# Softmax attention in a decoder trunk: weights normalised before they are transposed, value columns held stationary, output produced already transposed

## The edit

1. The softmax weights are divided by their sum while they are still rows: DVE's new `normal(b)` (denominator, reciprocal, and one product over all of `PR[b]`, 128x1024 for b = 0 and 1, 128x2048 for b = 2 and 3) comes between the exponentials and `weights_tp(b, ...)`, which now waits for `nm_ready`. `soft_out` is gone.
2. `weigh(b)` is turned around: the stationary operand is 64 value columns of one key/value head, the moving one is 512 columns of transposed weights (four heads), and the result lies on partitions 0 to 63 or 64 to 127 of one bank. It is 2 products for b = 0 and 1 and 4 for b = 2 and 3, in place of 8 and 16. The result is already transposed, so `out_rows_tp` (four times four transposes) and `OTOK` are gone, and `out_rows` copies straight from `weigh`'s bank.
3. The rows of `OT` then stand in another order, so `b_w_o` is loaded with its rows permuted: each unit by four DMAs of 512 KB onto 64 partitions, in place of one of 2 MB onto 128. `loads(n)` and `uses(n)` count them.
4. The lists are reordered. PE: `query(1, 0)` is whole ahead of the first transposes, the second half of `query(1, 1)` stands ahead of `scores(2)`, `project_out(0, 1, 0)` ahead of `weights_tp(2, 0)`, and `project_out(1, 0, 0)` ahead of `weights_tp(3, ...)`. DVE: `soft_in(3)` is cut in two with `normal(2)` between. PSUM banks are dealt out anew.

```diff
+def loads(n):
+    return 4 if n in (U_O, U_O + 1) else 1
...
-            u += [("c", cols(b_w_o[0], n)) for n in range(2)]
+            u += [("o", b_w_o[0].rearrange("(b s i d) f -> s d b i f", b=2, s=2, i=4)[:, :, :, :, n * FS:(n + 1) * FS])
+                  for n in range(2)]
...
         def load(eng, kind, src, s):
+            if kind == "o":
+                for z in range(2):
+                    for b in range(2):
+                        eng.dma_start(ring[z * HD:(z + 1) * HD, s, 4 * b:4 * b + 4, :], src[z, :, b]
+                                      ).then_inc(slot_full[s], 16)
+                return
...
-                pe.wait_ge(ex_ready, b + 1)
+                pe.wait_ge(nm_ready, b + 1)
...
-                for a in range(8):
-                    par, cc = a // 4, a % 4
-                    g = (4 * hb + cc) // 2
+                for s in range(2):
+                    g = 2 * hb + s
                     for kb in range(n + 1):
-                        m = pe.matmul(bk[AV_BANK[b]][:, a * HD:(a + 1) * HD], PTR[b][:, kb, a, :],
-                                      VT[:, kb, g * HD:(g + 1) * HD], start=kb == 0, stop=kb == n)
+                        heads = PTR[b][:, kb, :, :].rearrange("p (par cc) q -> p cc par q", par=2)[:, 2 * s:2 * s + 2]
+                        m = pe.matmul(bk[AV_BANK[b]][s * HD:(s + 1) * HD, :], VT[:, kb, g * HD:(g + 1) * HD], heads,
+                                      start=kb == 0, stop=kb == n)
...
-            query(1, 0, early)
+            query(1, 0)
             weights_tp(0, 0)
-            query(1, 0, late)
+            query(1, 1, early)
             weigh(0)
             weights_tp(1, 0)
-            query(1, 1, early)
-            weigh(1)
-            pe.wait_ge(av_ready, 1)
+            pe.wait_ge(ot_ready, 1)
             keys_tp(1)
             query_tp(1, 0)
             flip(1, 0)
-            out_rows_tp(0, 0)
-            out_rows_tp(0, 1)
+            query(1, 1, late)
+            weigh(1)
             scores(2)
-            query(1, 1, late)
             project_out(0, 0, 0)
...
+            project_out(0, 1, 0)
             weights_tp(2, 0)
-            project_out(0, 1, 0)
             weights_tp(2, 1)
             project_out(0, 1, 1)
             weigh(2)
+            project_out(1, 0, 0)
+            pe.wait_ge(ao_added, 2)
             weights_tp(3, 0)
             weights_tp(3, 1)
-            out_rows_tp(1, 0)
-            pe.wait_ge(ao_added, 2)
             rows_tp(0, LAST_BANK, last_tp)
-            pe.wait_ge(pt_ready, PT_FILLS[4])
-            project_out(1, 0, 0)
+            project_out(1, 1, 0)
             weigh(3)
-            project_out(1, 1, 0)
-            out_rows_tp(1, 1)
             route(0)
...
+            out_rows(0, 0)
             weights_out(1)
             keys_out(1)
-            for half in range(2):
-                out_rows(0, half)
+            out_rows(0, 1)
             query_out(1, 1)
             soft(2)
             weights_out(2)
             soft(3)
+            out_rows(1, 0)
             weights_out(3)
-            out_rows(1, 0)
...
+            def normal(b):
+                kw = (b // 2 + 1) * P
                 dve.wait_ge(ex_ready, b + 1)
                 den = sm(128 + 8 * (b % 2), 8)
                 then(dve.tensor_tensor(den, sm(96 + 8 * (b % 2), 8), sm(112 + 8 * (b % 2), 8), ALU.add))
                 then(dve.reciprocal(den, den))
+                dve.tensor_tensor(PR[b][:, :, 0:kw], PR[b][:, :, 0:kw], bc(den, kw), ALU.mult).then_inc(nm_ready, 1)
...
-            weights_out(0)
+            normal(0)
             keys(1)
+            weights_out(0)
+            normal(1)
             query_sum(1, 0)
-            soft_out(0)
-            soft_out(1)
...
-            soft_in(3)
+            add_bias(3)
+            normal(2)
+            max_in(3)
             add_out(0, 1).then_inc(ao_added, 1)
...
-            soft_out(2)
+            normal(3)
             last_rows(0)
             normed_rows(0)
             low_w(0, 0)
             low_w(0, 1)
-            soft_out(3)
             low_w(0, 2)
             out_rows(1, 1)
```

More of the change, by code:

```diff
@@ L67, in slot_of @@
     return (n % FRONT if n < U_OUT else 2 * (n - U_OUT)) if n < U_FF else RING[(n - U_FF) % SLOTS]
+def loads(n):
+    return 4 if n in (U_O, U_O + 1) else 1
 def uses(n):
-    return sum(slot_of(m) == slot_of(n) for m in range(n + 1))
+    return sum(loads(m) for m in range(n + 1) if slot_of(m) == slot_of(n))
 def fill_bank(kind, n):
@@ L276, in build @@
         SC_BANK = [[[4], [6]], [[0], [1]], [[0, 7], [4, 2]], [[0, 7], [4, 2]]]
-        PT_BANK = [[[4, 6]], [[0, 1]], [[3, 5], [3, 5]], [[3, 5], [0, 7]]]
-        AV_BANK = [7, 4, 4, 2]
+        PT_BANK = [[[4, 6]], [[0, 1]], [[3, 5], [0, 7]], [[4, 6], [0, 7]]]
+        AV_BANK = [7, 1, 4, 4]
         KV_BANK, Q_BANK, QT_BANK = [0, 2], [[1, 4], [3, 5]], [[0, 1], [2, 5]]
         RQ_BANK = [5, 3, 3, 3]
-        ROW_BANK, KT_BANK, OT_BANK, AO_BANK = [[4, 5], [6, 7]], [6, 7], [[6, 1], [4, 2]], [[6, 1], [3, 5]]
-        LAST_BANK, LOGIT_BANK = [[6, 1], [7, 4]], 0
+        ROW_BANK, KT_BANK, AO_BANK = [[4, 5], [6, 7]], [6, 7], [[6, 1], [3, 5]]
+        LAST_BANK, LOGIT_BANK = [[1, 2], [7, 4]], 0
         ROUTER = small[:, 280:344].rearrange("p (k n) -> p k n", n=EXPERTS)
@@ L340, in build @@
                              "kt_tp", "kt_ready", "qt_tp", "qt_ready"))
-        sc_mm, sc_ready, mx_ready, ex_ready, pt_tp, pt_ready, av_mm, av_ready = (
-            sem(n) for n in ("sc_mm", "sc_ready", "mx_ready", "ex_ready", "pt_tp", "pt_ready", "av_mm", "av_ready"))
-        ot_tp, ot_ready, ao_mm, ao_added = (sem(n) for n in ("ot_tp", "ot_ready", "ao_mm", "ao_added"))
+        sc_mm, sc_ready, mx_ready, ex_ready, pt_tp, pt_ready, av_mm, nm_ready = (
+            sem(n) for n in ("sc_mm", "sc_ready", "mx_ready", "ex_ready", "pt_tp", "pt_ready", "av_mm", "nm_ready"))
+        ot_ready, ao_mm, ao_added = (sem(n) for n in ("ot_ready", "ao_mm", "ao_added"))
         last_row, last_tp, last_ready = (sem(n) for n in ("last_row", "last_tp", "last_ready"))
@@ L1001, in weights_tp @@
             def weights_tp(b, kb):
-                pe.wait_ge(ex_ready, b + 1)
+                pe.wait_ge(nm_ready, b + 1)
                 for q in range(2):
-                    if b == 2 and kb == 1:
-                        pe.wait_ge(pt_ready, PT_FILLS[2] + q + 1)
                     for i in range(4):
@@ L1455, in out_rows @@
             def out_rows(t, half):
-                act.wait_ge(ot_tp, 2 * t + half + 1)
-                act.activation(OT[t][:, 4 * half:4 * half + 4, ::-1], as_quad(OT_BANK[t][half]), ACT.Copy
+                act.wait_ge(av_mm, 2 * t + half + 1)
+                act.activation(OT[t][:, 4 * half:4 * half + 4, ::-1], as_quad(AV_BANK[2 * t + half]), ACT.Copy
                                ).then_inc(ot_ready, 1)
@@ L1961, in soft_in, with add_bias @@
             def soft_in(b):
+                add_bias(b)
+                max_in(b)
+            def add_bias(b):
                 n, hb = b // 2, b % 2
@@ L1965, in soft_in @@
                 per = FS // kw
-                x = 64 * (b % 2)
                 dve.wait_ge(sc_mm, b + 1)
@@ L1974, in soft_in, with max_in @@
                 last.then_inc(sc_ready, 1)
+            def max_in(b):
+                n, hb = b // 2, b % 2
+                kw, x = (n + 1) * P, 64 * (b % 2)
                 dve.wait_ge(sc_ready, b + 1)
@@ L1983, in soft_in @@
                 dve.tensor_scalar(sm(80 + x, 8), sm(80 + x, 8), -1.0, None, ALU.mult).then_inc(mx_ready, 1)
-            def soft_out(b):
-                n, hb = b // 2, b % 2
+            def normal(b):
+                kw = (b // 2 + 1) * P
                 dve.wait_ge(ex_ready, b + 1)
@@ L2004, in out_rows @@
             def out_rows(t, half):
-                dve.wait_ge(ot_tp, 2 * t + half + 1)
-                dve.tensor_copy(OT[t][:, 4 * half:4 * half + 4, ::-1], as_quad(OT_BANK[t][half])).then_inc(ot_ready, 1)
+                dve.wait_ge(av_mm, 2 * t + half + 1)
+                dve.tensor_copy(OT[t][:, 4 * half:4 * half + 4, ::-1], as_quad(AV_BANK[2 * t + half])).then_inc(ot_ready, 1)
             def add_rows(t):
@@ L2034, in _ @@
             soft_in(1)
+            normal(0)
+            keys(1)
             weights_out(0)
-            keys(1)
+            normal(1)
             query_sum(1, 0)
-            soft_out(0)
-            soft_out(1)
             query_t(1, 0)
```

## The program it belongs to

```python
def sliding_window_attention(h, k, v, w_q, g_qnorm, sinks, rel_bias, w_o):
    q = rms_norm((h @ w_q).reshape(b_, s_, SW_KV_HEADS, SW_GROUP, SW_HD), g_qnorm)
    ...
    scores = jnp.einsum('bnqhgd,bnkhd->bhgnqk', qb, kb).astype(f32) * (SW_HD ** -0.5)
    ...
    scores = jnp.where(mask, scores + bias, NEG_INF)
    m = jnp.maximum(jnp.max(scores, axis=-1, keepdims=True), sink)
    p = jnp.exp(scores - m)
    denom = jnp.sum(p, axis=-1, keepdims=True) + jnp.exp(sink - m)
    out = jnp.einsum('bhgnqk,bnkhd->bnqhgd', p / denom, vb.astype(f32))
    return out.reshape(b_, s_, Q_W).astype(h.dtype) @ w_o
```

## Baseline

| what | value |
|---|---|
| time, median of 3 runs | 1582.59 us (1582.12 to 1586.21) |
| time of the profiled execution | 1585.74 us |
| its span in the trace | 1583.9 us |
| busy: PE, DVE, ACT, POOL | 98%, 74%, 57%, 4% |
| mean granted TensorE clock | 0.988 of full speed |

### Profiler output for the unedited kernel

The page is one execution under the profiler, slowest core; times in us unless marked ns, Lnnn a source line. Parts: engine busy times, 40 slices in busy tenths (PEclk is TensorE's granted clock), DMA queues, the critical chain, the costliest instruction groups (busy, mean ns, idle before and its releaser), DMA issues.

```text
span 1583.9 us, 20558 instructions
## 1 busy us (share of the span) xinstructions
PE 1547.6 (98%) x8124; PEld 1299.0 (82%) x8124; DVE 1168.9 (74%) x1078; ACT 909.4 (57%) x841; POOL 70.6 (4%) x53
## 2 busy tenths in 40 slices
PE   7999998999999998999999999999999999999998
PEld 6899967999996566888888888888888888888886
DVE  4977444544453564988988988988988988988985
ACT  1353422433341353677677677677677677777763
POOL 1000010000001100000000000000000000000000
PEclk9999998999999997999999999999999999999999
DMA  5311276454545316999999999999999999999990
GB/s 202 117 55 54 83 261 257 177 196 175 197 173 200 110 51 234 377 379 359 390 382 361 392 382 356 394 378 358 395 381 354 396 383 355 393 383 359 392 384 28
DMA packets 186655, 445.60 MB, mean 281 GB/s; under 512 B 5485, under 2 KB 5637, under 8 KB 186592
## 3 DMA queue, kind: packets, MB, share of 16 engines
q1 hardware_dynamic: 182528, 430.52, 73.6%
q0 software_dynamic: 4064, 14.20, 3.1%
HBM read 437.86 MB, written 7.89 MB: 281 GB/s over the span
## 4 chain that ended last, share of the span: by engine, by line
PE 97%; ACT 1%; DVE 1%; DMA 0%; issue 0%; SPq 0%; POOL 0%; DVEq 0%; ACTq 0%; POOLq 0%
PE bank L1205 13%; PE bank L1207 13%; PE bank L1206 13%; PE bank L1192 6%; PE bank L1190 6%; PE bank L1191 6%; PE bank L605 4%; PE bank L667 4%; PE bank L913 3%; PE bank L915 3%; PE bank L914 3%; PE bank L1038 2%; PE bank L851 2%; PE bank L777 2%; PE bank L955 2%; PE bank L899 1%
## 5 line engine op out<-in xcount | busy, mean ns | idle before, releaser
L2058 DVE TENSOR_TENSOR ring_r<-ring,buf_r 128x2048 fp32r<-128x2048 f32 x336 | 751.5, 2286 | 32.0 <-ACT buf_r L1496 32.0
L1496 ACT ACTIVATE buf_r<-ring 128x2048 fp32r<-128x2048 f32 x336 | 629.3, 1915 | 52.3 <-PE bank L1192 43.4
L1205 PE MATMUL bank<-ring_r,buf_r 128*128 128x512 f32 x896 | 355.6, 397 | 0.5 <-DVE buf_r L2171 0.5
L1207 PE MATMUL bank<-buf_r,buf_r 128*128 128x512 f32 x896 | 350.3, 391 | 0.0
L1206 PE MATMUL bank<-buf_r,buf_r 128*128 128x512 f32 x896 | 349.7, 390 | 0.0
L1207 PEld LDWEIGHTS bank<-buf_r,buf_r 128*128 128x128 f32 x896 | 168.6, 188 | 36.3
L1205 PEld LDWEIGHTS bank<-ring_r,buf_r 128*128 128x128 f32 x896 | 168.8, 188 | 33.8 <-DVE buf_r L2171 0.6
L1206 PEld LDWEIGHTS bank<-buf_r,buf_r 128*128 128x128 f32 x896 | 168.8, 188 | 33.6
L1190 PE MATMUL bank<-ring_r,buf_r 128*128 128x512 f32 x448 | 175.9, 393 | 0.0
L1192 PE MATMUL bank<-buf_r,buf_r 128*128 128x512 f32 x448 | 174.6, 390 | 0.0
L1191 PE MATMUL bank<-buf_r,buf_r 128*128 128x512 f32 x448 | 174.3, 389 | 0.0
(11 more groups left out here) (300 smaller groups left out, 1738.6 us busy)
## 6 DMA issues: line engine op xcount, KB each, us to landing
ring<-in_moe_w_gate SPq DMA_DIRECT2D x56, 2048.0 KB, 8.5
ring<-in_moe_w_up SPq DMA_DIRECT2D x56, 2048.0 KB, 8.5
ring<-in_moe_w_down SPq DMA_DIRECT2D x56, 2048.0 KB, 8.8
ring<-in_a_w_in SPq DMA_DIRECT2D x8, 2048.0 KB, 9.1
ring<-in_dense_w_gate SPq DMA_DIRECT2D x7, 2048.0 KB, 9.2
ring<-in_dense_w_up SPq DMA_DIRECT2D x7, 2048.0 KB, 9.1
ring<-in_dense_w_down SPq DMA_DIRECT2D x7, 2048.0 KB, 7.9
ring<-in_a_w_out SPq DMA_DIRECT2D x2, 2048.0 KB, 8.8
```

Of the source, the lines that this page charges most:

```text
L1205: pe.matmul(o, xh, low[:, c], start=k == 0, stop=False)
L1207: ins = pe.matmul(o, xh, high[:, c], start=False, stop=k == KT - 1)
L1496: act.activation(HB[m % NHB], half_words(m, U_MOE), ACT.Copy).then_inc(m_wh, 1)
L2058: dve.tensor_tensor(half_low(m, U_MOE), half_words(m, U_MOE), HB[m % NHB], ALU.subtract).then_inc(m_wl, 1)
```

## Timing with the edit

Change in run time: +0.20%.

The changed kernel took 1588.34 us, median of 20 runs (1585.92 to 1590.27); the kernel before, on the same chip and in the same session, 1584.78, median of 20 (1581.81 to 1587.91). The ratio is **1.0020, 95% interval 1.0013 to 1.0027**, that is 2.1 to 4.3 us: a little slower, by less than the 0.3% bound. The median of before was 2.2 us above the one of the three runs that the prediction started from, so the difference compares better with the forecast (3.6 against +4.0) than the absolute number does: 1588.3 against 1586.6, 0.3 us outside the span that the forecast gave itself (1585.5 to 1588.0), though inside the whole range.

A forecast was written before the change was run, and what follows sets the result against it. PE was taken to bound the kernel, so its saved work wins and its new waits lose. Five pieces of PE's list summed to +2.0 us, plus +2.0 for the clock: +4.0, a median of 1586.6, range 1583.0 to 1590.4.

The forecast's parts named there:

- A: PE's list from `query(1, 0)` to the end of `scores(2)`: +0.6 us, with 0.4 of wait for `flip(1, 0)`.
- B: From there to the end of `scores(3)`: -2.05 us, with PE idle 1.5 for POOL's power ahead of the flip.
- C: From there to the start of `weigh(2)`: +2.5 us, with PE idle 2.6 until DVE's `normal(2)` is done.
- D: From the start of `weigh(2)` to the start of `weigh(3)`: +2.5 us, with `weigh(2)` at 2.7.
- E: From `weigh(3)` to the last 16 projection records: -1.5 us, with PE idle 3.2 for DVE's copy behind `low_w(0, 2)`.
- all column products overlap: Rival, chance 0.06: halves overlap also in `weigh(2)` and `(3)`, 1.8 us for 2.7; sum +0.9, 1583.5, with a fall 1585.5.
- The clock: PE's clock falls to the lower level once, in E, with 4 us at half rate: +2.0 us.
- No overlap of the halves: Rival, chance 0.20: `weigh`'s column halves don't run side by side; 1587.2 us with the clock holding, 1589.2 with a fall.
- Two falls: Rival, chance 0.12: the clock falls in both C and E; +2.0 and 4.0 to 5.7, 1588.6 to 1590.3 us.
- A clock that holds: Rival, chance 0.22: the clock stays up in both C and E; +2.0, 1584.6 us.
- Late weights: Rival, chance 0.03: `b_w_o` lands late, since each DMA fills only 64 partitions; slower.
- Faster: Rival, chance 0.04: `nm_ready` for batch 2 comes within the 3.44 us PE covers, other waits going too; 1576.6 us.

The follow-up runs named there:

- e8: The edits of e1, e3 and e4 together on the changed kernel; median 1580.71 us, ratio to before 0.9972.
- e3: Changed kernel with the last half of the fourth query projection moved back behind `scores(2)`; median 1585.72 us, ratio to before 1.0003.
- e4: Changed kernel with `normal(2)` ahead of batch 3's scale and bias, PE's second transposes of batch 2 waiting for these; 1586.99 us, ratio to before 1.0013.
- e5: Changed kernel with both products of `weigh` sent to partitions 0 to 63, half of the heads left out; 1593.57 us, ratio to before 1.0058.
- e2: Changed kernel with three unread 512-column products added between the router and the last projections; 1585.13 us, ratio to before 0.9999.
- e7: Changed kernel with `b_w_o` loaded by two 2 MB DMAs, row permutation left out; 1588.96 us, ratio to before 1.0023.
- e1: Changed kernel with DVE's last output copy moved ahead of `low_w(0, 1)` and `low_w(0, 2)`; 1583.22 us, ratio to before 0.9989.
- e6: Changed kernel with the loops of `weigh` exchanged so products on the two column halves alternate; 1588.15 us, ratio to before 1.0020.

## Looking back

### Why the prediction was right, and where its steps missed

**What bounds it, and the sign.** This held: taking work from PE (6 us by the forecast, 7.2 as measured) did not shorten the program, because PE was handed waits. e8 is the test of this: with the waits nearly gone the same `weigh` and the same missing transposes give a stage 5.4 us shorter than before's.

**A.** +0.4 for +0.6. The wait of 0.4 for `flip(1, 0)` was not there: its two products (L993) followed the transposes at 544.01 without a pause. The two `weigh` were 1.01 each, for 0.95.

**B.** The wait for POOL's power was 1.39 us for 1.5, and e3 shows that it is work of PE that was missing there.

**C.** The wait was 2.33 us for 2.6. `normal(2)` took 2.30 in the chain, the value taken from the two other passes over 2048 elements, not the upper bound of 3.3; the transposes began 5.94 us after `scores(3)`, for 6.08. e4 shows the cause.

**D and E: this is the step that failed.** `weigh(2)` and `(3)` were priced at 2.7 us each, on the argument that only the middle two products can meet in the code's order; they took 1.91. That makes 0.8 in each of D and E, of which 0.2 to 0.3 went again in D: behind the copy the projection group took 3.67, its price in before too, where 3.44 was counted. In E the wait was sized rightly, 3.15 for 3.2, but two paths ended together there. ACT's `high_w(0, 2)` began right behind `weigh(3)`, and 1.9 us on it was done; DVE's first two `low_w` ended at 589.6, at the same moment within 0.1 us:

```profile
587.62 3.71 ACT L1492 ACTIVATE buf_r<-ring 128x2048 fp32r<-128x2048 f32 x2 [0.77 <-PE bank L1031]
```

The forecast named only the first path. With a `weigh(3)` any shorter the second would hold the copy alone, as the rival "all column products overlap" (0.06) had it; that rival gave +0.9 for the five pieces, and they measure +1.0, against the forecast's +2.0. From the end of `weigh(3)` to the last projections it is 5.0 us in the change and 5.0 in e5, where only the forecast's path can hold. The Trainium skill (TensorEngine Tiling (Array Packing), section Theoretical Speedup) gives up to twice the rate for a dimension of at most 64; the trace agrees, 1.9 times in `weigh(2)` (3.65 to 1.95), and the order in the code, which I set against it, was no argument.

**The clock.** One fall, in E, as forecast; it cost 2.6 us, for 2.0, since PE ran at half rate for 5.2 us (592.60 to about 597.8) where 4 were counted. e2 shows that it was the clock: with the copy as late and PE fed, the same 16 records took 7.12. The term was too small, `weigh` too dear, and the two misses partly cancel in the sum: +3.7 in the stage for +4.0. That closeness is luck. The medians' +3.6 does not bear out the sum term by term either: the two profiles differ by only 2.2 over the whole program.

The Trainium skill's rule, that waits between bursts of products bring the array back to half clock (TensorE: Matmul & The Clock Gate, section HAM oscillation), was borne out in E in all six profiles that had the wait of 3.14 to 3.16 us; behind the wait of 2.33 to 2.34 in C the clock fell in four of seven.

**The rivals.** No overlap of the halves: fell by e5. Two falls: not in the change's own profile, but in that of e7, which has the same order of work. Of the seven profiles with that wait in C four had the fall there, so over many executions its chance is not small; what the median holds of it I can't say from one profile each. A clock that holds: no. Late weights: fell by e7 and the DMA row. Faster: not as the change stood; e1 alone is enough for it, by one copy two places earlier in DVE's list. The rival looked for it at the first transposes of batch 2, where moving the product gained less.

**What stays open, and what the traces place.** The change's span was 2.2 us over before's, while attention began 1.6 later and its stage was 3.7 longer, so 3.1 went again behind it. The traces place most of it. Up to the end of the 32 products 1.15 us had come back (18.71 us from the last projections before, 17.56 after), as the clock's low stretch in the router stage covers less work. Another 1.6 is the third low stretch, at 618 to 622, of before's profile: four transposes of the first expert start at 636.03 before and 638.58 after, 2.55 apart, where the ends of the 32 products were 4.13 apart. Of the experiments e1 and e4 have such a third stretch too and the others have not. What decides which execution gets it, and whether the clock falls in C, is not shown by any run here.

### What to carry to other kernels

When a change takes work from the bounding engine, list what each of its waits will be afterwards and move the producers first: here one copy that stood two places too far back on DVE cost 5.8 us, wait and clock together, where 7.2 had been saved on PE. A piece of work that gets shorter also exposes the order of the next engine's list, so look for small copies behind long passes on the engine that feeds it. And price a pause of PE twice: once for itself, once for the clock that may fall behind it.

### What the runs showed of the hardware

- **The same pause does not always bring the clock down.** Seven profiles have the wait of 2.33 to 2.34 us ahead of `weights_tp(2, 0)`, behind dense work and with transposes after it. In three (the change, e1, e6) the clock held and the 16 transposes took 1.96 to 1.97 us; in four (e2, e3, e5, e7) it fell and they took 2.82 to 3.27, with the group behind them 0.4 to 0.8 longer in the chain. Both happened in kernels with the same instructions up to there.
- Behind `route(0)`'s narrow products the wait of 3.15 us came with a fall in six profiles of six, and the 16 records took 9.5 to 10.1 us, for 6.98 to 7.12 at the full clock. With the wait gone (e1, e8) or at 0.48 (e2) it held, three of three.
- Products of 64 columns of the array on opposite halves ran side by side whichever way they were interleaved: four products of 512 columns in 1.95 us as two and two, 1.94 alternating, 3.65 on one half.
